# A two-layer kernel: the second output projection divided along its contraction and its first half put between the attention's steps

**Trace summary.** How to read it: one execution, slowest core, us unless ns; L and a number is a source line. 1 busy time by engine, 2 the same in 40 slices (tenths; PEclk the granted TensorE clock), 3 DMA queues, 4 the chain that set the end, 5 groups by cost and what they waited for, 6 DMA issues and landing times.

```text
span 2594.9 us, 39847 instructions
## 1 busy us (share of the span) xinstructions
PE 2540.8 (98%) x18487; PEld 2288.5 (88%) x18487; DVE 1322.5 (51%) x1090; ACT 934.7 (36%) x846; POOL 185.3 (7%) x133
## 2 busy tenths in 40 slices
PE   7999999999999999999999999979999999999999
PEld 6988877899898898998779999657999899899897
DVE  3574515544444444445457556374554544554544
ACT  3421013443333333334444364054433333333332
POOL 0002120011021020020000001000000000000000
PEclk9999987999999999999999999779999999999999
DMA  7531014565555665556555555113554654654653
GB/s 237 180 130 66 29 39 161 172 186 195 189 179 184 194 195 181 183 189 226 178 167 173 186 166 154 44 65 134 191 189 152 214 192 166 219 179 152 227 163 130
DMA packets 317474, 425.39 MB, mean 164 GB/s; under 512 B 3913, under 2 KB 224365, under 8 KB 316669
## 3 DMA queue, kind: packets, MB, share of 16 engines
q1 hardware_dynamic: 315885, 416.59, 48.9%
q0 software_dynamic: 1136, 4.17, 0.5%
q10 hardware_dynamic: 288, 2.10, 0.2%
HBM read 420.74 MB, written 2.10 MB: 163 GB/s over the span
## 4 chain that ended last, share of the span: by engine, by line
PE 92%; issue 3%; DVE 3%; ACT 2%; SPq 0%; POOLq 0%; DMA 0%; POOL 0%; DVEq 0%; ACTq 0%
PE PS L552 76%; PE PS L722 2%; PE PS L743 2%; PE PS L540 2%; PE PS L813 1%; PE PS L812 1%; PE PS L588 1%; PE PS L882 1%; PE PS L1027 1%; PE PS L1122 0%; PE PS L669 0%; ACT arena_r L1177 0%; PE PS L989 0%; PE PS L1082 0%; PE PS L707 0%
## 5 line engine op out<-in xcount | busy, mean ns | idle before, releaser
L552 PE MATMUL PS<-arena_r,arena_r 128*128 128x256 f32 (+1 forms) x7232 | 1635.5, 303 | 4.3 <-DVE ring_r L1898 1.7
L552 PEld LDWEIGHTS PS<-arena_r,arena_r 128*128 128x128 f32 x7232 | 1180.3, 188 | 68.2 <-issue 6.4
L1628 DVE TENSOR_TENSOR ring_r<-ring,arena_r 128x2048 fp32r<-128x2048 f32 x324 | 749.1, 2315 | 711.9 <-ACT arena_r L1177 711.9
L1177 ACT ACTIVATE arena_r<-ring 128x2048 fp32r<-128x2048 f32 (+1 forms) x388 | 693.2, 1791 | 1048.4 <-PE PS L552 1048.2
L552 PE MATMUL PS<-arena_r,ring_r 128*128 128x256 f32 x3328 | 931.4, 280 | 0.0
L552 PEld LDWEIGHTS PS<-arena_r,ring_r 128*128 128x128 f32 x3328 | 625.6, 188 | 0.0
L552 PE MATMUL PS<-ring_r,arena_r 128*128 128x512 f32 (+1 forms) x1312 | 508.7, 388 | 0.0
L552 PE MATMUL PS<-arena_r,actT_r 128*128 128x512 f32 (+1 forms) x1184 | 457.3, 386 | 0.0
L552 PEld LDWEIGHTS PS<-ring_r,arena_r 128*128 128x128 f32 x1312 | 246.7, 188 | 53.2 <-issue 1.0
L552 PEld LDWEIGHTS PS<-arena_r,actT_r 128*128 128x128 f32 x1184 | 222.8, 188 | 46.3
L552 PE MATMUL PS<-actT_r,arena_r 128*128 128x256 f32 (+1 forms) x656 | 184.5, 281 | 0.0
(11 more groups left out here) (321 smaller groups left out, 1475.9 us busy)
## 6 DMA issues: line engine op xcount, KB each, us to landing
ring<-in_w_in SPq DMA_DIRECT2D x38, 2048.0 KB, 8.0
ring<-in_w_ffn_up SPq DMA_DIRECT2D x32, 2048.0 KB, 9.5
ring<-in_w_ffn_down SPq DMA_DIRECT2D x32, 2048.0 KB, 8.0
ring<-in_w_gate SPq DMA_DIRECT2D x22, 2048.0 KB, 8.1
ring<-in_w_up SPq DMA_DIRECT2D x22, 2048.0 KB, 8.1
ring<-in_w_out SPq DMA_DIRECT2D x16, 2048.0 KB, 8.1
ring<-in_w_down SPq DMA_DIRECT2D x12, 2048.0 KB, 8.0
ring<-in_w_down SPq DMA_DIRECT2D x20, 1024.0 KB, 5.1
```

Of the source, the lines that this page charges most:

```text
L552: mm = pe.matmul(dst, r32(w, early), r32(x, early), start=first and q == 0, stop=last and q == 2)
L1177: return act.activation(dst, src, ACT.Copy, scale=scale)
L1628: v.tensor_tensor(r32(u), u, high_of(HIW[j]), ALU.subtract).then_inc(S["w_low"], counts(units, j))
```

**Old kernel.**

- time, median of 3 runs: 2593.94 us (2593.85 to 2596.51)
- the profiled execution's own time, and its span: 2596.68 us, 2594.9 us
- mean granted TensorE clock of the span: 0.975
- TensorE matmuls busy: 2540.8 us (98%)
- VectorE busy: 1322.5 us (51%)
- ScalarE busy: 934.7 us (36%)
- GpSimd busy: 185.3 us (7%)
- chain that ended last, TensorE's share: 92%

**Computes.**

```python
n = rms_norm_2(x, attn_norm_g)
proj = n @ w_in
(g_qkv, g_lr, g_out, nq, kc, vc, ks, vs, kw, vw, ng) = jnp.split(proj, offsets, axis=-1)
...
# first mixer: gated linear attention, 4 heads, values of 256
o = rms_norm_2(o, norm_g) * jax.nn.silu(out_gate)
...
# second mixer: 8 query heads and 2 key/value heads of 128
qh = rms_norm_2(heads(q), q_g)
k_cmp = rms_norm_2(compress(heads(kc_raw, hk), k_pos, k_w1, k_w2), kc_g)
k_sel = rms_norm_2(heads(ks_raw, hk), ks_g)
k_win = rms_norm_2(heads(kw_raw, hk), kw_g)
# for each block of queries: three softmax attentions (compressed, selected, window)
out = gb[..., 0:1] * o_cmp + gb[..., 1:2] * o_sel + gb[..., 2:3] * o_win
...
h = x + jnp.concatenate([gla_out, nsa_out], axis=-1) @ w_out   # 2048 x 2048: rows 0-1023 take gla_out
m = rms_norm_2(h, ffn_norm_g)
return h + (jax.nn.silu(m @ w_gate) * (m @ w_up)) @ w_down
```

**Change tried.** The chunks of the gate columns are reordered: the queries first, the output gate after them. GpSimd squares keys and queries while the gate columns still run, TensorE sums the squares there, and VectorE and ScalarE norm the keys and find the queries' factors there. The output projection is divided along its contraction: its first half (the 1024 rows that take the first mixer's output) comes as sixteen pieces of two contraction tiles by 512 columns, each between two steps of the attention, and each 512 columns of it are added to the residual by themselves; the second half comes after the attention. Scores start before the last step of the scan, and use three banks of PSUM in place of four; each half's transposes of probabilities are ahead of the piece that stands between them and their products. The diff, cut to its core:

```diff
-    SQ = area(16896, 12, T)
-    RK = area(19968, 2, 2 * T)
+    QSQ, KSQ = area(HTL_AT, 8, T), area(GC + 4096, 4, T)
+    RK = area(GC + 5120, 2, 2 * T)
...
-            column_halves(N_GOQ + c, "w_in_2", 2064 + CW * c)
+            column_halves(N_GOQ + c, "w_in_2", 2064 + CW * ((c + 2) % 4))
...
-        load_loop(N_OUT2, 4, "w_out_2", 0)
+        for n in range(N_OUT2, N_F2):
+            w2, s, k0 = W["w_out_2"].rearrange("(k p) n -> p k n", p=P), n % 2, 8 * (n >= N_REST2)
+            load(n, [slot(s)[:, 8 * h:8 * h + 8, :] for h in range(2)],
+                 [w2[:, k0:k0 + 8, CW * (2 * s + h):CW * (2 * s + h + 1)] for h in range(2)])
...
-        gate_query(2, 1, 2, 3)
+        gate_query(2, 1, 2)
+        pe.wait_ge(S["gsc_masked"], len(GLA_HALF) + 1)
+        pe.wait_ge(S["nsq_ready"], 1)
+        for i in range(2):
+            mm = pe.matmul(PS[:, 4 + i, :], con("ones"), KSQ[:, 2 * i:2 * i + 2, :].rearrange("p a b -> p (a b)"),
+                           start=True, stop=True)
+        mm.then_inc(S["k_sums"], 1)
+        pe.wait_ge(S["nsq_ready"], 2)
+        for t in range(TT):
+            for h in range(NH):
+                mm = pe.matmul(PS[:, 6, t * NH + h:t * NH + h + 1], QSQ[:, h, t * P:(t + 1) * P], con("ones")[:, 0:1],
+                               start=True, stop=True)
+        mm.then_inc(S["k_sums"], 1)
+        gate_query(2, 3)
 
         pe.wait_ge(S["gqk_ready"], 1)
-        pe.wait_ge(S["gsc_masked"], len(GLA_HALF) + 1)
+        pe.wait_ge(S["k_var"], 2)
...
+        def scores(t, s):
+
+            nk = (t + 1) * P
+            for h in range(NH):
+                u = (t * 2 + s) * NH + h
+                if u >= 3:
+                    pe.wait_ge(S["sc_read"], u - 2)
+                pe.matmul(PS[:, u % 3, 0:nk], GOQ[:, 8 + h, t * P:(t + 1) * P], NK[:, 4 + 2 * s + h // GRP, 0:nk],
+                          start=True, stop=True).then_inc(S["sc_ready"], 1)
+
+        def block_scores(t):
+            for h in range(NH):
+                mm = pe.matmul(PS[:, 3, h * NB:(h + 1) * NB], GOQ[:, 8 + h, t * P:(t + 1) * P],
+                               KCMP[:, h // GRP * NB:(h // GRP + 1) * NB], start=True, stop=True)
+            mm.then_inc(S["cs_ready"], 1)
+
+        pe.wait_ge(S["groups_read"], 15)
+        pe.wait_ge(S["nk_ready"], 2)
+        pe.wait_ge(S["side_copied"], 6)
+        scores(0, 0)
         scan_step(NCH - 1)
-        compress(1, range(CB // 2))
+        scores(0, 1)
+        compress(1, range(CB)).then_inc(S["w_used"], 4)
...
+        scores(1, 0)
...
+        scores(1, 1)
...
+        def first_half(*qs):
+
+            for q in qs:
+                n, j, e, c = N_OUT2 + q // 8, q % 8 // 2, q % 2, q // 4
+                if q % 4 == 0 and c >= 2:
+                    pe.wait_ge(S["sum_step"], SUM["first2"] + 2 * c - 3)
+                pe.wait_ge(S["w_low"], half_count(n, q % 8))
+                wh, wl = (a.rearrange("p (k n) -> p k n", k=2) for a in (HIO[q % 4], half_at(n % 2, q % 8)))
+                for k in range(2):
+                    for t in range(TT):
+                        x, tok = 2 * (q % 4) + k, slice(t * P, (t + 1) * P)
+                        mm = three(first_sums[c][:, t, :], (XH2[:, x, tok], actT[:, x, tok]), (wh[:, k, :], wl[:, k, :]),
+                                   x == 0, x == 7)
+                mm.then_inc(S["w_used" if e else "half_used"], 1)
+
+        pe.wait_ge(S["gla_low"], 1)
+        first_half(0)
+        pe.wait_ge(S["nk_ready"], 3)
+        block_scores(0)
+        first_half(1)
+        pe.wait_ge(S["cs_read"], 1)
+        block_scores(1)
+        first_half(2, 3, 4, 5, 6, 7)
...
+        def attention(t, kv, meanwhile):
+
+
+            parts, g0 = PARTS[t], kv * len(PARTS[t]) + t * KVH * len(PARTS[0])
+            o = PS[:, kv, :]
+
+            def turned(q):
+                (s, kt), g = parts[q], g0 + q
+                if g >= 4:
+                    pe.wait_ge(S["pt_copied"], g - 3)
+                pe.wait_ge(S["prob_ready"], t * 3 + s + 1)
+                for j in range(GRP):
+                    h, dst = kv * GRP + j, PS[:, PT_BANKS[g % 4], j * P:(j + 1) * P]
+                    if s == 2:
+                        mm = pe.transpose(dst[0:NB], PCM[:, t, h, :], ident)
+                    else:
+                        mm = pe.transpose(dst, PSW[t][:, s, h, kt * P:(kt + 1) * P], ident)
+                mm.then_inc(S["pt_ready"], 1)
+
+            for q in range(min(4, len(parts))):
+                turned(q)
+            first_half(meanwhile)
+            if t:
+                pe.wait_ge(S["att_out"], kv + 1)
+            for q, (s, kt) in enumerate(parts):
+                g = g0 + q
+                pe.wait_ge(S["pt_copied"], g + 1)
+                if s == 2:
+                    mm = pe.matmul(o, VCMP[:, kv, :], PTC[g % 4], start=False, stop=True)
+                else:
+                    mm = pe.matmul(o, VSW[:, s, kt, kv * DH:(kv + 1) * DH], PTR[g % 4], start=(q == 0), stop=False)
+                mm.then_inc(S["pt_used"], 1)
+                if q + 4 < len(parts):
+                    turned(q + 4)
 
         pe.wait_ge(S["sc_read"], 32)
-        pe.wait_ge(S["side_copied"], 7)
...
-        pe.wait_ge(S["gla_low"], 1)
+        pe.wait_ge(S["cs_read"], 2)
+        pe.wait_ge(S["sum_step"], SUM["first2"] + 2)
+        attention(0, 0, 8)
+        attention(0, 1, 9)
+        first_half(10, 11)
+        attention(1, 0, 12)
+        attention(1, 1, 13)
+        first_half(14, 15)
...
-            split_tokens(N_OUT2 + c, pair[c % 2], lambda k: XH2[:, k, :], lambda k: actT[:, k, :],
-                         after={0: lambda: turn("n5", c - 1)} if c else None)
+            n = N_REST2 + c // 2
+            if c >= 2:
+                pe.wait_ge(S["sum_step"], SUM["out2"] + c - 1)
+            for j in (2 * (c % 2), 2 * (c % 2) + 1):
+                pe.wait_ge(S["w_low"], split_count(n, j))
+                wh, wl = (a.rearrange("p (k n) -> p k n", k=4) for a in (HIW[j], unit_at(n % 2, j)))
+                for k in range(4):
+                    for t in range(TT):
+                        x, tok = 8 + j % 2 * 4 + k, slice(t * P, (t + 1) * P)
+                        mm = three(pair[c % 2][:, t, :], (XH2[:, x, tok], actT[:, x, tok]), (wh[:, k, :], wl[:, k, :]),
+                                   x == 8, x == KT - 1)
+                mm.then_inc(S["w_used"], 1)
+                if j % 2 == 0 and c:
+                    turn("n5", c - 1)
...
+        def high_first(*qs):
+
+            for q in qs:
+                n, j = N_OUT2 + q // 8, q % 8 // 2
+                if q % 4 == 0:
+                    act.wait_ge(S[f"w_loaded{2 * (n % 2) + j // 2}"], 16 * (n // 2 + 1))
+                if q < 2:
+                    act.wait_ge(S["w_used"], used(N_GOQ + 3))
+                elif q < 4:
+                    act.wait_ge(S["on_read"], 1)
+                elif q % 2:
+                    act.wait_ge(S["w_used"], 4 * N_OUT2 + (q - 4) // 2 + 1)
+                else:
+                    act.wait_ge(S["half_used"], 4 * (N_CMP - N_KCVC) + (q - 4) // 2 + 1)
+                copy(r32(HIO[q % 4]), half_at(n % 2, q % 8)).then_inc(S["w_high"], 1)
...
+        low_half(g3, 0, 1)
+        v.wait_ge(S["k_sums"], 1)
+        for i in range(2):
+            ins = v.tensor_scalar(RK[:, i], PS[:, 4 + i, :], 1.0 / DH, EPS, ALU.mult, ALU.add)
+        ins.then_inc(S["k_var"], 1)
+        v.wait_ge(S["k_sums"], 2)
+        v.tensor_scalar(QRS.rearrange("p t h -> p (t h)"), PS[:, 6, 0:TT * NH], 1.0 / DH, EPS, ALU.mult, ALU.add)\
+            .then_inc(S["k_var"], 1)
+        low_half(g3, 2)
+        v.wait_ge(S["k_root"], 1)
+        v.reciprocal(RK[:, 0], RK[:, 0])
+        low_half(g3, 3)
+        link(v.reciprocal(RK[:, 1], RK[:, 1]))
         gate_query(2)
-        low_half(g3, 4, 5, 6, 7)
-        for c in range(NCH - 1):
+        qg = COL["nsa_q_norm_g_2"]
+        link(v.tensor_scalar(QKG, pcol[:, qg + 1:qg + 4], pcol[:, qg:qg + 1], None, ALU.mult))
+        low_half(g3, 4)
+        for s in range(2):
+            k = NK[:, 4 + 2 * s:6 + 2 * s, :].rearrange("p a t -> p (a t)")
+            v.scalar_tensor_tensor(k, k, QKG[:, 1 + s:2 + s], RK[:, s], ALU.mult, ALU.mult).then_inc(S["nk_ready"], 1)
+        low_half(g3, 5)
+        v.wait_ge(S["k_root"], 2)
+        link(v.reciprocal(QRS, QRS))
+        link(v.tensor_scalar(QRS, QRS, DH ** -0.5, None, ALU.mult))
+        low_half(g3, 6, 7)
+        for c in range(2):
             states(c)
         gate_query(3)
+        states(2)
...
+        def low_first(*qs):
+
+            for q in qs:
+                n = N_OUT2 + q // 8
+                v.wait_ge(S["w_high"], half_count(n, q % 8))
+                u = half_at(n % 2, q % 8)
+                v.tensor_tensor(r32(u), u, high_of(HIO[q % 4]), ALU.subtract).then_inc(S["w_low"], 1)
+
+        def add_first(c):
+            v.wait_ge(S["w_used"], 4 * N_OUT2 + 2 * c + 2)
+            for t in range(TT):
```

(193 more changed lines are left out.)

78 lines of the change are left out of this document (24 added, 54 removed).

**Forecast.** TensorE was taken as the bound, losing clock and waits: 47 to win, less 10 at the start, 4 of waits between steps and 3 in the gate columns, is 30 us less, 2564 us, range 2549 to 2577.

**After the run.** New time over old: 0.9957, so close to no change.

The changed kernel takes 2582.91 us (2577.65 to 2585.05, six runs) against 2593.89 us before: ratio 0.9957, interval 0.9942 to 0.9972, so 7 to 15 us faster. A second measurement of both gave 2580.81 against 2594.01 us, ratio 0.9946 (0.9929 to 0.9962).

A forecast was written before the change was run, and what follows sets the result against it.

The forecast's parts named there:

- the forecast left 10: Start of the second-mixer stretch, where the clock is lowest: 10 us of loss would remain, helped only by early scores and moved sums.
- The bound of 47 us of idle time and low clock: Second mixer and its attention, 1652 to 1755.5 us: 21.6 us idle plus about 26 us low clock, at most 47 to win.
- the 8.7 us for probabilities: Second mixer and its attention: TensorE's wait for probabilities, called the longest of the waits that projection pieces would fill.
- 4 us of waits between its steps: Attention with the pieces: some waits of 1 to 3 us should remain, 4 us taken off the gain.
- The fear that VectorE would not keep up there: Attention: VectorE becomes a serial chain, TensorE waits at each step, some 10 us lost per stage; 2603 us, slower 0.03.
- the pieces would start at about 1684 us: Projection's first half cannot start before the first mixer's output is split, read as about 1684 us.
- the early scores as a help: Start of the second-mixer stretch: early scores, with the sums of squares having left, are the only help before the pieces.
- The gate columns cost 4.4 us in place of 3: Gate columns: TensorE gets about 3 us for the sums of squares, taken off the gain.
- That VectorE would hide its own part: Gate columns: VectorE, 40.6 of 60 us busy, can hide most of the 8 to 9 us it gains.

**Why the direction was right and the gain a third of the forecast.**

The kernel was forecast to get 30 us faster, to 2564 us, with a range of 2549 to 2577. It came to 2582.91 us, 11 us faster (7 to 15), outside the range. The main cause: 30 us of idle time and low clock remain in the 56.6 us between the third scan step and the first piece of the divided projection, where the forecast left 10.

- **The bound of 47 us of idle time and low clock was about right.** The kernel before lost 21.7 us idle and 28 to 30 us by low clock from the third scan step to the end of its output projection; the changed one loses 15.5 and 17 to 20. In it the 8.7 us for probabilities were read as the longest wait; they are three waits together, the longest of 4.9 us, which changes nothing in the sum.
- **The pieces do fill the attention.** The forecast left 4 us of waits between its steps. Measured: 70.44 of 72.6 us busy at a granted clock of 1.00. With all pieces put behind the attention the kernel took 2601.27 us, 18 us more, the clock of the attention fell to 0.78, and a wait of 5.3 us for probabilities came back. The fear that VectorE would not keep up there did not come true: it is busy 49.3 of 72.6 us.
- **The failed step is that the pieces would start at about 1684 us with 10 us of loss ahead of them.** They start at 1712.7 us, with 30. The 1684 us fits the order of the kernel before, where VectorE's product of the mixer's output with its gate starts at 1674.49 us, 22.7 us after the third scan step; in the changed kernel it starts at 1699.01, 42.7 us after it. The line of the kernel before:

```profile
1674.49 3.23 DVE L2085 SCALAR_TENSOR_TENSOR actT<-PS,pcol,arena 128x256 f32<-128x256 f32 x8 [2.06 <-PE PS L1051]
```

  The change itself put work into that path. Eight early scores stand ahead of the last scan step and stop at the fourth, for 5.64 us, because their three banks of PSUM wait for VectorE, which is at the norm; eight more stop for 4.22 us; then the whole second compression, 13.70 us, runs before the turn. The forecast counted the early scores as a help. With the last scan step ahead of them, and nothing else moved, the kernel took 2576.72 us, 4 to 6 us less.
- **The low clock was in the bound, but was not priced where it would stay.** In this stretch TensorE is busy 43.25 of 56.6 us at 0.61: 13.4 us idle, and 17 us by the clock. For much of it TensorE runs at the lower of its two levels, 1.2 GHz: a pair of the scan's matmuls takes 1.04 us there and 0.57 at 2.4 GHz. When matmuls without use filled the two longest waits, the kernel took 2572.40 us against 2580.81 beside it, and the compression 8.37 us in place of 13.70. So some 7 to 8 us of the missing 19 are clock that two waits of together 9.9 us took away. The Trainium skill, "TensorE: Matmul & The Clock Gate", section "HAM oscillation — how this bites in real kernels", describes, for waits for DMA, that a wait between bursts of matmuls makes the next burst start at the half rate. This case's traces agree, for waits for VectorE: from the third scan step to the compression the granted clock was 0.54 with the waits and 1.00 with them filled. The waits are not the whole of it: with them filled the clock still fell to 0.50 within the compression, with TensorE busy throughout, and what brought that about is open.
- **An earlier first piece is not enough by itself.** With the mixer's output path put ahead of everything the first piece started 24 us earlier with 14 us of loss ahead of it, but the kernel took 2577.60 us, only 4 to 5 us less: 4.9 us of waiting for the split of the output are in those 14, and behind the start 1.8 us for the compression's activation, other idle time between the steps and low clock took some 10 us where the changed kernel loses 2. The stretch is a chain of scan step, norm, turn, product and split across three engines, and there is little other work for TensorE in it. How much of the remaining loss a better order could win is open.
- **The gate columns cost 4.4 us in place of 3**, 96.3 against 91.9 us. The sums of squares (L1020 and L1026) take TensorE about 5.3 us there at full clock, and right behind them, from 1599.2 to 1605 us, the clock is 0.71 with TensorE busy throughout, some 1.7 us more; the kernel before ran there at 1.00. The forecast had nothing for the clock here. That VectorE would hide its own part held: it is busy 49.4 of 60 us in place of 40.6, with two reciprocals of 3.35 us each.

The sum with the measured terms: 50 us of loss before, less 30 ahead of the first piece, 2 between the steps and 4.4 in the gate columns, leaves about 13. The traces say 15.1 us and the runs 11.

**What to carry to other kernels.**

Dense work moved into the waits of a chain is worth its idle time and the clock besides, but only from the moment when its inputs exist: trace the path that makes those inputs through the new order of every engine, and price the stretch ahead of it with its clock. Work that is brought forward as a filler must not wait itself ahead of the critical step in the same queue, as the early scores do with three banks here. A wait on TensorE can cost about as much after it as in it: here two waits of 9.9 us took some 7 to 8 us of clock besides. A test with matmuls without use in the wait tells the two apart.

**What the runs showed of the hardware that was not expected.**

- The low clock outlasts an unbroken stretch of work. In the changed kernel TensorE was busy 13.50 of 13.50 us in the second compression (64 rows of matmuls of 31 columns), and the granted clock stayed at 0.50 throughout, after the two waits of 5.64 and 4.22 us:

```profile
1682.00:1695.50 13.50, 13.50 (x66) 13.50 (x65) 5.20 (x7) 6.26 (x32) 0.00 (x0) 0.50 0.01 2
```

  It was back at 1.00 before the pieces began: from 1706.6 to 1712.7 us, in the last scores ahead of the first piece, where TensorE was busy 4.78 of 6.10 us.

- The clock also falls with no wait ahead of it. With the waits filled it went from 1.00 to 0.50 within the same compression, at about 1683 us, and with the turn moved ahead from 0.89 to 0.50. In the changed kernel's gate columns it fell right behind the sums of squares:

```profile
1599.20:1605.00 5.80, 5.80 (x38) 5.80 (x38) 0.66 (x2) 1.37 (x3) 0.00 (x0) 0.71 0.00 1
```

  These are readings of traces; no run changed the compression or the sums to find the cause.
- 74 matmuls more made the kernel 8.4 us faster (7 by the ratios).
- Reciprocals are dear, as VectorE's timeline in the gate columns shows:

```profile
1605.63 3.35 DVE L2177 RECIPROCAL arena<-arena 128x512 f32<-128x512 f32 x1
```

  Two reciprocals of 128x512 on VectorE take some 3.35 us each, where a difference of 128x1024 takes 1.23; in the gate columns they cost nothing that shows, as TensorE stayed busy 95.92 of 96.3 us.
